# The first expert query from the unnormalised residual, with the norm's token factor applied as it leaves PSUM

### Which function is being tuned?

```python
h = x + concat([o_g, o_m]) @ w_out                 # residual
c = h * rsqrt(mean(h*h) + eps) * g_ffn             # RMSNorm: a factor per token, a weight per feature
q = (c @ w_q).reshape(n, 8 heads, 2, 64)
s = einsum('nhpd,hpkd->nhpk', q, sub_keys)         # 2 x 128 scores a head
# top 16 of each half, top 16 of the 16 x 16 sums -> 16 experts a head
hid = gelu(einsum('nd,nhkd->nhk', c, u_tab[experts]))
y   = einsum('nhk,nhkd->nd', softmax(top) * hid, v_tab[experts])
# also an output: the recurrent state after the prompt, k_end^T @ v per GLA head
```

### Which lines change?

The query of head 0 is taken from the residual times the norm's weight (`rawh`), which VectorE writes as each output tile arrives. The token factor `rstd` multiplies the query as it leaves PSUM, on VectorE, in place of ScalarE's copy. The sum of squares is placed inside query 0, the prompt state behind scores 0, and the normalised tiles are made in three groups: 0 to 4 ahead of the query's product, 5 to 8 behind it, 9 to 15 behind the first choice of experts. TensorE waits for all of them, and for the copy of the prompt state, before the first transposes. GpSimd waits for the prompt state before its first gather.

```diff
+        rawh = proj[:, KM:KM + KT, :]
...
+            pool.wait_ge(gs_mm, 1)
             for j in range(LAG):
                 gather_u(j)
...
-            act.wait_ge(gs_mm, 1)
-            own(act.activation(gsp[:, 0:512], ps[:, 4, :], ACT.Copy))
-            act.activation(gsp[:, 512:1024], ps[:, 5, :], ACT.Copy).then_inc(gs_out, 1)
...
-            query_copied(0)
             scores_copied(0)
+            act.wait_ge(gs_mm, 1)
+            own(act.activation(gsp[:, 0:512], ps[:, 4, :], ACT.Copy))
+            act.activation(gsp[:, 512:1024], ps[:, 5, :], ACT.Copy).then_inc(gs_out, 1)
             turned(0)
...
-            sum_squares(2)
-            (the prompt state's eight matmuls)
+            def prompt_state():
+                (the same eight matmuls)
...
             def query_tile(h):
...
+                if h == 0:
+                    pe.wait_ge(banks_free, (W_OUT + NOUT // SLOTS) * SLOTS + 1)
                 for kt in range(KT):
                     if h == 0:
-                        pe.wait_ge(normed, KT + kt + 1)
-                    mm = pe.matmul(ps[:, h % 2, 0:N], wring[:, h % 2, kt * P:(kt + 1) * P], aT[:, kt, :], start=(kt == 0), stop=(kt == KT - 1))
+                        pe.wait_ge(rawh_set, kt + 1)
+                    mm = pe.matmul(ps[:, h % 2, 0:N], wring[:, h % 2, kt * P:(kt + 1) * P], (aT if h else rawh)[:, kt, :],
+                                   start=(kt == 0), stop=(kt == KT - 1))
+                    if h == 0 and kt == KT - 3:
+                        sum_squares(2)
...
             query_tile(0)
             head_scores(0)
+            prompt_state()
+            pe.wait_ge(normed, 2 * KT)
+            pe.wait_ge(gs_out, 1)
             turn_normed(0)
...
+                    dve.tensor_scalar(rawh[:, bass.ds(i * SLOTS + k, 1), :].rearrange("p a n -> p (a n)"), x_,
+                                      gffn[:, bass.ds(i * SLOTS + k, 1)], None, ALU.mult).then_inc(rawh_set, 1)
                     add_square(x_)
...
-            normalise(2, xT, aT, gffn, normed)
+            dve.wait_ge(roots, 2)
+            own(dve.reciprocal(rstd[:, :], rstd[:, :]))
+
+            def normed_by(a, b):
+                for kt in range(a, b):
+                    dve.scalar_tensor_tensor(out=aT[:, kt, :], in0=xT[:, kt, :], scalar=gffn[:, kt:kt + 1],
+                                             in1=rstd[:, :], op0=ALU.mult, op1=ALU.mult).then_inc(normed, 1)
+
+            normed_by(0, 5)
+            dve.wait_ge(query_mm, 1)
+            dve.tensor_tensor(qpT[:, 0, :], ps[:, 0, 0:N], rstd[:, :], ALU.mult).then_inc(query_out, 1)
+            normed_by(5, 9)
...
             dve.wait_ge(score_out, 2)
             top_lists(0)
             top_pairs(0)
+            normed_by(9, KT)
+            dve.wait_ge(gs_mm, 1)
             dve.wait_ge(cn_out, 4)
```

More of the change, by code:

```diff
@@ L313, in program @@
         sq_summed = sem("sq_summed")
+        rawh_set = sem("rawh_set")
         sample_step = sem("sample_step")
@@ L1148, in _ @@
                 tiles(i, W_OUT, proj[:, OT:OT + KT, :])
-            sum_squares(2)
[L1150 to L1154, removed]
+            def prompt_state():
+                for h in range(GH):
+                    for t in range(2):
+                        mm = pe.matmul(ps[:, 4 + h // 2, (h % 2) * GDV:(h % 2 + 1) * GDV], kend[:, t, h * P:(h + 1) * P],
+                                       vnat[:, t, h * GDV:(h + 1) * GDV], start=(t == 0), stop=(t == 1))
+                mm.then_inc(gs_mm, 1)
             def query_tile(h):
```

### Where does the old version spend its time?

One profiled execution on the slowest core, in us unless ns is written; L12 is line 12 of the kernel. 1 busy time (PEld: TensorE's weight loads), 2 busy tenths in 40 slices (PEclk: granted clock), 3 DMA queues, 4 the chain that ended last, 5 costly groups with the idle time before them and its releaser, 6 DMA issues.

```text
span 2390.2 us, 27292 instructions
## 1 busy us (share of the span) xinstructions
PE 1989.8 (83%) x9778; PEld 1136.5 (48%) x9778; DVE 1154.1 (48%) x2245; ACT 359.5 (15%) x757; POOL 808.9 (34%) x598
## 2 busy tenths in 40 slices
PE   8999999997999996777777777677777777799986
PEld 6777765555777772222222222232223332246744
DVE  4000111125651477676757676747555565435602
ACT  2000100014420021111111111111011101111211
POOL 0000000000000066565646565555455455445430
PEclk9999999997999999999999999999999999999997
DMA  8799889971343299999999999999999999999997
GB/s 329 291 412 412 346 342 373 370 290 71 126 162 140 89 405 421 421 421 421 422 421 421 422 421 418 420 412 411 421 422 421 421 421 411 421 385 391 422 384 275
DMA packets 141505, 860.75 MB, mean 360 GB/s; under 512 B 16625, under 2 KB 17458, under 8 KB 55250
## 3 DMA queue, kind: packets, MB, share of 16 engines
q0 software_dynamic: 85248, 612.41, 62.1%
q1 hardware_dynamic: 55570, 244.57, 26.4%
q10 hardware_dynamic: 576, 2.36, 0.3%
HBM read 849.84 MB, written 9.44 MB: 360 GB/s over the span
## 4 chain that ended last, share of the span: by engine, by line
DMA 40%; PE 40%; issue 5%; POOL 5%; DVE 5%; ACT 3%; SPq 1%; POOLq 0%; ACTq 0%; DVEq 0%
DMA aT<-in_vt,big 17%; DMA big<-in_vt,big 12%; PE ps L1256 9%; PE ps L956 8%; DMA wring<-in_vt,big 8%; PE ps L834 5%; PE ps L877 4%; POOL big L539 4%; PE ps L970 2%; DVE big L1657 2%; PE ps L868 2%; DMA big<-in_u,big 2%; PE ps L1137 1%; POOL wring L547 1%; ACT L713 1%
## 5 line engine op out<-in xcount | busy, mean ns | idle before, releaser
L1657 DVE CUSTOM_DVE_ANT_0 big<-big 128x2048 f32<-128x2048 f32 x288 | 660.1, 2292 | 228.8 <-DMA big<-in_u,big 198.7
L539 POOL DMA_INDIRECT big<-in_u,big x288 | 435.2, 1511 | 393.5 <-DVE big L1639 167.1
L1256 PE MATMUL ps<-wring 128*128 128x512 f32 x816 | 381.6, 612 | 122.2 <-DMA wring<-in_vt,big 122.2
L1256 PE MATMUL ps<-aT,wring 128*128 128x512 f32 x816 | 374.7, 602 | 119.4 <-DMA aT<-in_vt,big 119.4
L1256 PEld LDWEIGHTS ps<-wring 128*128 128x128 f32 x816 | 150.3, 193 | 349.5 <-issue 202.0
L1256 PEld LDWEIGHTS ps<-aT,wring 128*128 128x128 f32 x816 | 147.9, 190 | 342.4 <-issue 183.3
L1256 PE MATMUL ps<-big,wring 128*128 128x512 f32 x416 | 194.4, 611 | 72.8 <-DMA big<-in_vt,big 72.8
L757 ACT ACTIVATE wring<-ident,big 128x128 f32<-128x128 f32 x256 | 101.8, 399 | 941.9 <-PE ps L1256 941.9
L547 POOL DMA_INDIRECT aT<-in_vt,big x114 | 149.9, 1315 | 202.3 <-PE ps L1256 146.4
L956 PE MATMUL ps<-aT,wring 128*128 128x288 f32 x768 | 206.0, 423 | 6.7 <-DVEq L1496 5.8
L547 POOL DMA_INDIRECT wring<-in_vt,big x116 | 141.0, 1216 | 193.7 <-PE ps L1256 139.1
(11 more groups left out here) (325 smaller groups left out, 1972.8 us busy)
## 6 DMA issues: line engine op xcount, KB each, us to landing
big<-in_kT SPq DMA_DIRECT2D x112, 512.0 KB, 11.4
big<-in_v SPq DMA_DIRECT2D x108, 512.0 KB, 6.0
wring<-in_w_in SPq DMA_DIRECT2D x48, 1024.0 KB, 8.5
wring<-in_w_out SPq DMA_DIRECT2D x16, 1024.0 KB, 4.8
states<-in_v SPq DMA_DIRECT2D x20, 512.0 KB, 6.7
big<-in_w_ple SPq DMA_DIRECT2D x9, 1024.0 KB, 15.7
states<-in_kT SPq DMA_DIRECT2D x16, 512.0 KB, 12.2
wring<-in_w_pq SPq DMA_DIRECT2D x8, 1024.0 KB, 7.0
```

The costliest lines, as they stand in the source:

```text
L539: pool.indirect_dma_start(uring[j % UR], None, A["u"], bass.IndirectOffsetOnAxis(ap=eidx[:, j:j + 1], axis=0)).then_inc(u_in[j % UR], 16)
L1256: mm = pe.matmul(ps[:, 4 * t + c, :], diag[:, j % 4, :], vring2[j % VR][:, c * 512:(c + 1) * 512], start=(j % P == 0), stop=(j % P == P - ...
L1657: dve.tensor_tensor_reduce(prod, uring[j % UR], cnat[:, tile_of(j), :], 1.0, 0.0, ALU.mult, ALU.add, hid[:, j:j + 1]).then_inc(u_read, 1)
```

### How long did it take before?

| what | value |
|---|---|
| median of three runs | 2394.05 us |
| the profiled execution, its span | 2391.89 us, 2390.2 us |
| granted TensorE clock, mean | 0.977 |
| DMA over the span | 360 GB/s, 849.84 MB read from HBM |
| PE, DVE, ACT, POOL busy | 83%, 48%, 15%, 34% |
| chain of work that ended last | DMA 40%, PE 40%, issue 5%, POOL 5%, DVE 5%, ACT 3% |

### What was predicted before the run?

DMA engines were taken as full (421 GB/s) once the expert gathers run, so lost DMA time moves the end. 8 to 10 us lost less 1.1 us of earlier start, about 8 us net, gave 2402 us, range 2394.5 to 2408.

### Faster or slower?

Change in run time: +0.34%.

The changed kernel took 2402.32 us (median of six runs, 2399.67 to 2404.45) against 2393.95 us (six runs) for the kernel before: a ratio of 1.0034, 95% interval 1.0024 to 1.0044, so slower by 5.7 to 10.5 us. The profiled execution has a span of 2400.2 us, 10.0 us more than before.

A forecast was written before the change was run, and what follows sets the result against it.

The forecast's parts named there:

- The early query gains little: At the hand-over: query starts about 809 instead of 814.84, but the first top-16 search and first gather come only 1.1 us earlier.
- The late first dot product: After the first search: TensorE waits for all sixteen normalised tiles, moving the first dot product from 842.90 to 859.
- lose 2 us to its clock: TensorE after idling 12 us: its matmuls run slower, adding some 2 us before the first dot product.
- The size of the loss: During the gathers: 8 to 10 us of lost DMA time, less 1.1 us of earlier start, about 8 us net.
- the gathers run out near 853: At the gather ring: only seven gathers fit, 17.5 us, full about 853; then DMA engines wait for dot products and searches.
- Nothing is caught up: Behind the loss: no lost time can be caught up while DMA sets the pace.
- one gate: At the first dot product, which waits for the second head's scores: 19 us from TensorE's restart at 838 give 857.
- The other side: At the ring: later query weights fill holes, late dot products are hidden, 2393 us; chances faster 0.08, same 0.17.

### Why was the prediction right?

The main cause, first: TensorE waits, before its first transposes, for normalised tiles that VectorE makes only behind the first search. That puts the transposes at 837.46 us, from 823.91, and queries 1 to 7 with them. The dot products that need these queries come late, the ring of seven gathered rows stays full (GpSimd stands 17.65 us), and the DMA engines run short of work (a busy share of 0.72 at 860 to 872 us, where the kernel before has 1.01). With that wait alone added to the kernel before, the time was 1.0033 of it (1.0020 to 1.0045), where the whole change gave 1.0034 (1.0024 to 1.0044), and the bytes moved between 800 and 932 us fell from 314 to 282 GB/s, where the whole change gave 281. With the normalising put ahead of the search and all else as changed, the ratio was 1.0008 (0.9999 to 1.0017).

- **The time.** 2402 us was predicted, slower with a chance of 0.75; 2402.32 us was measured.
- **The early query gains little.** The forecast was that the sum of squares, behind fourteen of sixteen weight tiles, and five normalising steps give most of the query's six microseconds away, and that 1.1 us is left. Measured: 1.5 us for the first search (823.20 against 824.72) and the first gather (835.31 against 836.84), 1.4 us when counted from the addition of the last residual tile. With the sum behind six tiles instead, the search began 3.35 us sooner still and the ratio fell to 1.0019 (1.0010 to 1.0028): the place of the sum was the limit.
- **The late first dot product.** Forecast 859, measured 858.60. The forecast let TensorE idle 12 us and lose 2 us to its clock; it idled 10.27 us, and its sixteen transposes took 3.67 us where they take 1.97 us in the kernel before, 1.7 us more. The mechanism and its sizes came as forecast here.
- **The size of the loss.** 8 to 10 us of DMA time less 1.1 us of earlier start were forecast, about 8 us net. The bytes that were not moved by 932 us make 10.3 us net in the profile, the fall of the DMA share in the same time 6.6 us; by the times it is 5.7 to 10.5 us. The forecast had the gathers run out near 853, but the DMA share stays near 1 up to 858 us and falls to 0.18 at 862 to 864. The 8 to 10 us were judged and not added up from such steps, so that the forecast comes within 1 us of the measured time is in part luck.
- **Nothing is caught up.** This holds only roughly. From 932 to 2200 us both kernels move 417 GB/s, which leaves room for 3 us. In the profile of the changed kernel the span grew by 10.0 us for 10.3 us of missing bytes, but with the wait alone by 5.9 us for 10.0 us.
- **What was incomplete.** The forecast counted the loss through one gate, the dot products that wait for the second head's scores. More hangs on the late queries. With the first two dot products moved ahead of those scores, the first one ran at 843.51 and the time stayed (1.0045, with 1.0032 to 1.0059). The gate still held the third dot product, which ran at 864.02 instead of 867.60. The DMA share at 860 to 872 us rose from 0.72 to 0.91, but VectorE later stood 5.79 us at the product that needs the Gelu, which ScalarE takes behind the copy of query 6, and at 896 to 908 us the share fell from 0.96 to 0.76. With that product moved back as well, 291 GB/s were moved between 800 and 932 us instead of 281, and the time still wasn't distinguishable from the changed kernel's (1.0037, with 1.0024 to 1.0051). So the late queries act through several waits; which share each has is not settled. All of them run behind the same TensorE wait, so the forecast had the right source of the loss though not all of its ways.
- **The other side.** That the ring and the later loads of query weights hide the delay was priced at 2393 us. It did not: seven gathers were issued by 844, GpSimd then stood 17.65 us, and the DMA engines ran out of work at the end of that wait.

### What carries over to other kernels?

Where transfers fill the rest of a kernel, count the bytes moved by a fixed time: bytes missing there, divided by the later rate, estimate the loss (here 10.3 us for a span that grew by 10.0, but 10.0 us for one that grew by 5.9). An earlier first transfer seems worth about as much as it is earlier. When two profiles are compared, count from an event that both share, since the work ahead ended up to 3 us apart here. Work that is put behind a long step to bring that step forward must not be what another engine's whole queue waits for; follow each such queue to all that it feeds, here scores, the Gelu and the first rows of the second table. Where a wait was moved and nothing came of it, look in the trace for the next wait on the same late producer before the theory is dropped.

### What did the runs show of the hardware?

TensorE paid for its idle time. After 10.27 us without work the granted clock was 0.76 as a mean over 836 to 848 us, where the kernel before, busy throughout, had 1.00; the levels are 1.2 and 2.4 GHz, so this is a mixture of both, and the transposes took 3.67 us where they take 1.97. With the normalising ahead of the search, TensorE had idled only 1.41 us before the transposes and they took 1.94 us. The Trainium skill (TensorE: Matmul & The Clock Gate, Part 1: The HAM clock gate) says that "the default state is throttled, and activity releases the throttle"; this trace agrees, 3.67 us after 10.27 us of idling and 1.94 us after 1.41 us.

ScalarE's change to the Gelu's table took 1.28 us (894.81 to 896.09 with the first dot products moved), and the Gelu began 0.02 us later. The Trainium skill (ScalarE: Activation LUTs, What ACT_TABLE_LOAD costs) gives about 1.28 us for the load and 1.38 us more for a drain; this trace shows the first and no room for the second between the copy's end at 894.80 and the Gelu at 896.11, so here the measured 1.3 us counts.
